# Expert results stored by token: indirect stores, plain loads in the last stage, six tiles summed on TensorE

### Which function is being tuned?

```python
def hier_route(xt, w_coarse, b_coarse, w_fine, b_fine):
    ...
    p_grp, grp = lax.top_k(pc, 1)
    ...
    topv, topi = lax.top_k(pf, TOP_K)                  # TOP_K = 2, both in one group
    topv = topv / jnp.sum(topv, axis=-1, keepdims=True)
    return grp * EXPERTS_PER_GROUP + topi, p_grp * topv

def moe_experts(xt, expert_idx, weights, wg, wu, wd):
    ...
    def expert_block(args):
        xblk, e = args
        return (jax.nn.silu(xblk @ wg[e]) * (xblk @ wu[e])) @ wd[e]
    yb = lax.map(expert_block, (xb, blk_e))
    y = jnp.zeros((T + 1, D), xt.dtype).at[tok_buf].add(yb.reshape(P, D) * w_buf[:, None])
    return y[:T]

hp = h + moe_experts(ht, idx, wts, wg, wu, wd)
y_prompt = rmsnorm(hp, norm_final)                     # and y_sample
```

### What does the change do?

Each expert's page but the last two is now stored by GpSimd with an indirect transfer to `token_rows`: row t for a token's lower expert, row 1088 + t for its upper one. Empty slots get a row number out of bounds and are not written. The row numbers come from VectorE operations added to the routing of every tile, wider list matmuls on TensorE, and one more list matmul. In the last stage SyncE loads both halves of `token_rows` with plain transfers, the upper half once pages 0 to 29 are stored; GpSimd then gathers, over these rows, only those that lie in the pages of the last two experts, with indices out of bounds for all others. The final gain is loaded ahead of the last stage. Six tiles (places 0, 2, 3, 4, 6, 7) are summed on TensorE, the fifth and sixth in the first and second bank pair again. The 17 pages of `token_rows` are cleared beforehand, besides 16 pages as before.

```diff
+    tkd = nc.dram_tensor("token_rows", (2 * T, D), F32).ap()
...
-    ON_PE = TAIL[0:NT - 1:2]
+    ON_PE = [TAIL[i] for i in (0, 2, 3, 4, 6, 7)]
...
 (sync)
+            sp.wait_ge(xturned, 2 * NE)
+            sp.wait_ge(s0, 16 * (LATE // P // 2))
+            sp.wait_ge(s1, 16 * (LATE // P // 2))
+            for i, t in enumerate(TAIL):
+                sp.wait_ge(used, max(rows_at[i][1], spent("u", NE - 2, 1)))
+                sp.dma_start(yb[t][0:rows_of(t), :], tkd[t * P:t * P + rows_of(t), :]).then_inc(yb_in[t], 16)
+            sp.wait_ge(s0, 16 * (LAST // P // 2))
+            sp.wait_ge(s1, 16 * (LAST // P // 2))
+            for i, t in enumerate(TAIL):
+                sp.wait_ge(used, rows_at[NT + i][1])
+                sp.dma_start(ya[t][0:rows_of(t), :], tkd[T + t * P:T + t * P + rows_of(t), :]).then_inc(ya_in[t], 16)
+                if i == 2:
+                    sp.wait_ge(used, spent("d", NE - 2, 0))
+                    sp.dma_start(gf[:, :], io["norm_final"].partition_broadcast(P)).then_inc(norm_in, 16)
...
 (gpsimd)
+            def scatter(n):
+                if n == 0:
+                    pool.wait_ge(rowed, 2)
+                pool.wait_ge(emptied, n + 1)
+                pool.indirect_dma_start(tkd, bass.IndirectOffsetOnAxis(ap=rows[:, n:n + 1], axis=0), ye[n % 2][:, :], None,
+                                        bounds_check=2 * T - 1, oob_is_err=False).then_inc(stored[n % 2], 16)
...
             for i, t in enumerate(TAIL):
                 r = rows_of(t)
-                pool.wait_ge(used, rows_at[NT + i][1])
+                pool.wait_ge(ya_in[t], 16)
                 pool.indirect_dma_start(ya[t][0:r, :], None, ysd,
-                                        bass.IndirectOffsetOnAxis(ap=sidx[0][0:r, t:t + 1], axis=0),
-                                        bounds_check=SLOTS - 1, oob_is_err=False).then_inc(ya_in[t], 16)
+                                        bass.IndirectOffsetOnAxis(ap=lidx[0:r, t:t + 1], axis=0),
+                                        bounds_check=(2 + OVER) * P - 1, oob_is_err=False).then_inc(late_in[t], 16)
...
 (tensor)
-            for t in ON_PE:
+            for t in ON_PE[0:4]:
                 lower(t)
-            for t in ON_PE:
+            for j, t in enumerate(ON_PE):
                 upper(t)
+                if j in (2, 3):
+                    lower(ON_PE[j + 2])
...
 (scalar)
-                act.wait_ge(emptied, n + 1)
-                act.dma_start(ysd[n * P:(n + 1) * P, :], ye[n % 2][:, :]).then_inc(stored[n % 2], 16)
+                if n == NE - 2:
+                    act.wait_ge(emptied, n + 1)
+                    act.dma_start(ysd[0:P, :], ye[n % 2][:, :]).then_inc(s3, 16)
...
 (vector)
+            def row_values(n):
+                R, rows = slice(0, rows_of(n)), rows_of(n)
+                nc.vector.tensor_tensor(turn[R, 0:1], eid[R, n, 0:1], eid[R, n, 1:2], ALU.is_gt)
+                nc.vector.tensor_tensor(turn[R, 1:2], eid[R, n, 1:2], eid[R, n, 0:1], ALU.is_gt)
+                ve.drain()
+                nc.vector.scalar_tensor_tensor(out=rowv[R, :], in0=turn[R, :], scalar=float(T),
+                                               in1=tokg[R, n:n + 1].to_broadcast([rows, 2]), op0=ALU.mult, op1=ALU.add)
+                ve.drain()
+                for k in range(2):
+                    last = nc.vector.tensor_scalar(tokoh[n % 2][R, k, 1, :], oh[R, k, n, :], rowv[R, k:k + 1], None, ALU.mult)
...
```

More of the change, by code:

```diff
@@ L82, in build @@
     htd = nc.dram_tensor("ffn_rows", (T, D), F32).ap()
-    ysd = nc.dram_tensor("expert_rows", (SLOTS, D), F32).ap()
+    ysd = nc.dram_tensor("expert_rows", ((2 + OVER) * P, D), F32).ap()
+    tkd = nc.dram_tensor("token_rows", (2 * T, D), F32).ap()
     slot_tok = nc.dram_tensor("slot_token", (SLOTS + 2 * P, 1), I32).ap()
@@ L1726, in build @@
     nil = at("nil", [P, 256], F32, o5 + 12800)
+    CLEARS = OVER + 2 * T // P
+    assert 2 * T % P == 0
     gate_of = lambda i, g: sg[g] if i <= LEAD else sgx[3 * (i - LEAD - 1) + g]
@@ L1789, in build @@
     f2 = f + 3552 + 4 * OVER * NE
+    flag = at("flag", [P, NT, 2], F32, f2 + 256)
+    below30 = at("below30", [P, NT], F32, f2 + 352)
+    early = at("early", [P, NT], F32, f2 + 416)
+    idxf = at("idxf", [P, NT, 2], F32, f2 + 480)
+    fixa = at("fixa", [P, NT], I32, f2 + 576)
+    tokg = at("tokg", [P, NT], F32, f2 + 704)
+    turn = at("turn", [P, 2], F32, f2 + 768)
+    rowv = at("rowv", [P, 2], F32, f2 + 800)
+    vac = at("vac", [P, NE], F32, f2 + 832)
     ove = at("ove", [P, OVER], I32, f2)
@@ L1793, in build @@
     wfix = at("wfix", [P, NT], F32, f2 + 192)
-    assert OVER <= 16 and f2 + 256 <= CON
+    assert OVER <= 16 and f2 + 960 <= CON
     which = [at("which", [P, 2, P], F32, OS + 49152 + 1024 * i) for i in range(2)]
-    tokoh = [at("tokoh", [P, 2, NE], F32, OS + 51200 + 256 * i) for i in range(2)]
+    tokoh = [at("tokoh", [P, 2, 2, NE], F32, OS + 51200 + 512 * i) for i in range(2)]
     wgd = io["w_e_gate"][0, :, :, :].rearrange("e (p k) n -> e p k n", p=P)
@@ L1820, in build @@
     e0 = OS + 49152
-    xe = [at("xe", [P, D], F32, e0 + 4096 * i) for i in range(2)]
+    xe = [at("xe", [P, D], F32, e0 + 4096 - 4096 * i) for i in range(2)]
     xeh = [at("xeh", [P, KC, P], F32R, e0 + 8192 + 4096 * i) for i in range(2)]
@@ L1828, in build @@
     tcur = at("tcur", [P, 1], I32, f + 288)
+    rows = at("rows", [P, NE], I32, f + 160)
     ye = [at("ye", [P, D], F32, o5 + 4096 * i) for i in range(2)]
@@ L1839, in build @@
     LATE = (NE - NG) * P
+    LAST = (NE - 2) * P
     TAIL = [0, FULL, *range(1, FULL)]
@@ L1855, in build @@
     yb_in = [nc.alloc_semaphore(name=f"lower_rows_in{t}") for t in range(NT)]
+    late_in = [nc.alloc_semaphore(name=f"late_rows_in{t}") for t in range(NT)]
     yo = [at("yo", [P, D], F32, 4096 * i if i < FULL else OS) for i in range(NT)]
@@ L1858, in build @@
     junk = at("junk", [P, D], F32, OS + 8192)
-    ON_PE = TAIL[0:NT - 1:2]
+    ON_PE = [TAIL[i] for i in (0, 2, 3, 4, 6, 7)]
     ON_DVE = [t for t in TAIL if t not in ON_PE]
-    dg = at("dg", [P, len(ON_PE), P], F32, e0 + 24576)
+    dg = [at("dg", [P, P], F32, e0 + 24576 + 512 * j + 2048 * (j >= 4)) for j in range(len(ON_PE))]
     fours = lambda t: t[:, :].rearrange("p (k n) -> p k n", k=4)
@@ L1879, in build @@
                 ctx, "o", "t in g u d turned copied hidden silued mult hturned hcopied down read out passed")
-        norm_in, diagonal, summed, added, inverted, finished, returned, closed, written, part_sum, part_square, eps_added, lowered, fix0, fix1, fixed = sems(
+        norm_in, diagonal, summed, added, inverted, finished, returned, closed, written, part_sum, part_square, eps_added, lowered, fix0, fix1, fixed, rowed, s3 = sems(
             ctx, "z", "norm_in diagonal summed added inverted finished returned closed written part_sum "
-                      "part_square eps_added lowered fix0 fix1 fixed")
-        ctx.held += ya_in + yb_in
+                      "part_square eps_added lowered fix0 fix1 fixed rowed s3")
+        ctx.held += ya_in + yb_in + late_in
         yp = io["out0"].rearrange("b t d -> (b t) d")
@@ L1921, in further @@
                         eng.indirect_dma_start(fx[i % 2][0:r, :], None, ysd,
-                                               bass.IndirectOffsetOnAxis(ap=lidx[0:r, t:t + 1], axis=0),
-                                               bounds_check=SLOTS - 1, oob_is_err=False).then_inc(fix_in[i % 2], 16)
+                                               bass.IndirectOffsetOnAxis(ap=fixa[0:r, t:t + 1], axis=0),
+                                               bounds_check=(2 + OVER) * P - 1, oob_is_err=False).then_inc(fix_in[i % 2], 16)
                 if eng.engine == nc.vector.engine:
@@ L1929, in further @@
                                                        in1=yb[t][0:r, :], op0=ALU.mult, op1=ALU.add).then_inc(fixed, 1)
+                if eng.engine == nc.sync.engine:
+                    eng.wait_ge(written, 1)
+                    eng.dma_start(gf[:, :], io["norm_final"].partition_broadcast(P)).then_inc(norm_in, 16)
                 if eng.engine == nc.tensor.engine:
@@ L1932, in further @@
                     eng.wait_ge(fixed, NT)
+                    eng.wait_ge(norm_in, 32)
         @block.sync
@@ L1970, in _ @@
                 sp.dma_start(half_view(raw[q % RAW], q), half_src(q)).then_inc(loaded[q % RAW], 16)
+            sp.wait_ge(xturned, 2 * NE)
[12 more added lines that the diff above has]
+                    sp.dma_start(gf[:, :], io["norm_final"].partition_broadcast(P)).then_inc(norm_in, 16)
             sp.wait_ge(used, len(halves))
+            sp.wait_ge(norm_in, 16)
             def body(b, e):
@@ L2006, in _ @@
                 pool.wait_ge(branched, 3 * b + 3)
-                dst = ysd[b * P + NE * P:b * P + NE * P + P, :].rearrange("p (a c) -> p a c", c=256)
-                pool.dma_start(dst, nil[:, :].unsqueeze(1).to_broadcast([P, D // 256, 256])).then_inc(cleared, 16)
```

(113 more changed lines are left out.)

1 line of the change is left out of this document (removed).

### What did one profiled run look like?

One profiled execution on the slowest core, in us unless ns is written; L12 is line 12 of the kernel. 1 busy time (PEld: TensorE's weight loads), 2 busy tenths in 40 slices (PEclk: granted clock), 3 DMA queues, 4 the chain that ended last, 5 costly groups with the idle time before them and its releaser, 6 DMA issues.

```text
span 1792.9 us, 25501 instructions
## 1 busy us (share of the span) xinstructions
PE 1750.5 (98%) x10330; PEld 1556.7 (87%) x10330; DVE 1049.5 (59%) x1310; ACT 860.3 (48%) x1093; POOL 117.7 (7%) x130
## 2 busy tenths in 40 slices
PE   8999999999999999999999999989999999999995
PEld 7888888989898899999999988878888888888882
DVE  5347765433354431233243155669898999989886
ACT  4235554232543331221122223257878888888873
POOL 0010000000000020000000000010000100001022
PEclk9999999999999999999999999989999999999997
DMA  5241111111122131212231142189999999999996
GB/s 193 83 121 31 31 33 37 36 47 53 28 71 77 42 104 60 89 60 88 63 108 45 59 168 71 54 309 397 418 414 413 416 416 411 418 408 416 415 393 254
DMA packets 139530, 329.42 MB, mean 184 GB/s; under 512 B 14746, under 2 KB 91414, under 8 KB 114709
## 3 DMA queue, kind: packets, MB, share of 16 engines
q1 hardware_dynamic: 123764, 272.25, 41.1%
q0 software_dynamic: 10896, 38.74, 5.7%
q10 hardware_dynamic: 4752, 16.78, 2.3%
HBM read 285.63 MB, written 39.87 MB: 182 GB/s over the span
## 4 chain that ended last, share of the span: by engine, by line
PE 62%; DMA 1%; issue 1%; DVE 1%; POOL 0%; ACT 0%; DVEq 0%; POOLq 0%; ACTq 0%
PE banks L72 8%; PE banks L70 8%; PE banks L71 8%; PE banks L2236 7%; PE banks L2238 7%; PE banks L2237 6%; PE banks L2262 3%; PE banks L2264 3%; PE banks L2263 3%; PE banks L2115 2%; PE banks L2117 2%; PE banks L2116 2%; PE banks L2222 2%; PE banks L2246 1%; PE banks L2145 1%
## 5 line engine op out<-in xcount | busy, mean ns | idle before, releaser
L2727 DVE TENSOR_TENSOR low<-raw,hig 128x2048 fp32r<-128x2048 f32 x192 | 431.2, 2284 | 57.0 <-ACT hig L2429 54.9
L2429 ACT ACTIVATE hig<-raw 128x2048 fp32r<-128x2048 f32 x192 | 359.1, 1915 | 23.7 <-ACT ye L2502 14.5
L2236 PE MATMUL banks<-hig,xel 128*128 128x512 f32 x512 | 203.1, 397 | 0.0
L2238 PE MATMUL banks<-hig,xeh 128*128 128x512 f32 x512 | 200.2, 391 | 0.0
L2237 PE MATMUL banks<-low,xeh 128*128 128x512 f32 x512 | 199.7, 390 | 0.0
L70 PE MATMUL banks<-xhi,glo 128*128 128x384 f32 (+1 forms) x552 | 180.0, 326 | 1.9 <-PEq L65 1.9
L72 PE MATMUL banks<-xhi,ghi 128*128 128x384 f32 (+1 forms) x552 | 180.1, 326 | 0.0
L71 PE MATMUL banks<-xlo,ghi 128*128 128x384 f32 (+1 forms) x552 | 180.0, 326 | 0.0
L70 PE MATMUL gproj<-xhi,glo 128*128 128x384 f32 (+1 forms) x384 | 130.1, 339 | 0.0
L72 PE MATMUL gproj<-xhi,ghi 128*128 128x384 f32 (+1 forms) x384 | 125.3, 326 | 0.0
L71 PE MATMUL gproj<-xlo,ghi 128*128 128x384 f32 (+1 forms) x384 | 125.2, 326 | 0.0
(11 more groups left out here) (488 smaller groups left out, 3495.1 us busy)
## 6 DMA issues: line engine op xcount, KB each, us to landing
raw<-in_w_e_gate_dram SPq DMA_DIRECT2D x64, 1024.0 KB, 7.9
raw<-in_w_e_up_dram SPq DMA_DIRECT2D x64, 1024.0 KB, 8.2
raw<-in_w_e_down_dram SPq DMA_DIRECT2D x64, 1024.0 KB, 7.5
graw<-in_w_in_dram SPq DMA_DIRECT2D x39, 512.0 KB, 3.8
expert_rows<-ye ACTq DMA_DIRECT2D x31, 512.0 KB, 8.3
xt<-in_x_prompt_dram SPq DMA_DIRECT2D x16, 512.0 KB, 3.7
expert_rows<-nil POOLq DMA_DIRECT2D x16, 512.0 KB, 4.0
braw<-in_w_branch_dram SPq DMA_DIRECT2D x24, 256.0 KB, 3.0
```

What stands on the lines that cost most here:

```text
L2236: nc.tensor.matmul(bank[:, :], xel[n % 2][:, kk, :], wh[:, k, :], start=(kk == 0), stop=False)
L2238: last = nc.tensor.matmul(bank[:, :], xeh[n % 2][:, kk, :], wh[:, k, :], start=False, stop=(kk == KC - 1))
L2429: nc.scalar.activation(hig[q % HI][:, :], raw[q % RAW][:, :], ACT.Copy).then_inc(high, 1)
L2727: nc.vector.tensor_tensor(low[q % RAW][:, :], raw[q % RAW][:, :], hig[q % HI][:, :].bitcast(F32), ALU.subtract).then_inc(lowed, 1)
```

### How long did it take before?

| | |
|---|---|
| median of 3 runs | 1794.68 us |
| the profiled execution | 1794.56 us, span 1792.9 us |
| PE busy | 1750.5 us (98%) |
| DVE busy | 1049.5 us (59%) |
| ACT busy | 860.3 us (48%) |
| POOL busy | 117.7 us (7%) |
| granted TensorE clock, mean | 0.991 |
| chain that ended last | PE 62%, DMA 1%, DVE 1% |
| `expert_rows<-ye`, issued by ACT | x31, 512.0 KB each, 8.3 us to landing |
| DMA rate, slices 29 to 38 of 40 | 393 to 418 GB/s |

### Did it help?

Run time stayed within half a per cent, up by 0.19%.

The changed kernel takes 1798.69 us (median of 12 runs, 1795.15 to 1802.23); the kernel before takes 1794.92 us in the 12 runs beside it (1793.70 to 1798.27). The ratio is 1.0019, 95% interval 1.0011 to 1.0026: slower by 3.4 us by the ratio, by 3.8 us by the medians. The profiled execution took 1800.66 us, its span is 1799.0 us.

A forecast was written before the change was run, and what follows sets the result against it. TensorE was taken to bound the kernel up to the last expert, so only the last stage could shrink: 1.7 us gained there, 0.3 us charged for routing, sum -1.4 us, giving 1793.3 us, range 1789.5 to 1797.0 us.

The forecast's parts named there:

- TensorE bounds the kernel up to the last expert: Up to the last expert: stores moved from ScalarE to GpSimd and smaller writes bring nothing; only the stage from 1758 us can shrink.
- the gathers move few rows, so that the wait for them goes: Last stage, upper rows: TensorE's 3.93 us idle for a gather and ScalarE's 2.80 us wait for the seventh tile's matmuls go.
- the stage's beginning stays: Last stage: TensorE does lower rows of four tiles, 8.80 us, then 1.88 us of upper rows; ScalarE starts at 1768.62 us.
- The 1.7 us to be gained by tiles that come in time: Last stage: seventh tile in place at 1780.0 us instead of 1781.74 us, the end moving by the same 1.7 us.
- The 0.3 us charged for the added routing work: Routing: added VectorE operations cost 0.3 us, most hidden by the first expert's gather waiting 6.95 us for the residual rows' store.
- GpSimd's last gather was to be issued at about 1775 us: Last stage: GpSimd's last gather is issued at about 1775 us, as before, early enough.
- The strongest way to a slower end: VectorE routing work delays the first gather some 3 us, TensorE takes 3.75 us for two tiles; about 1798.5 us; no own chance.

### Why was the prediction wrong?

The kernel was to take 1793.3 us (range 1789.5 to 1797.0 us), 1.4 us less than before. It took 1798.69 us and is slower by 3.4 us (ratio 1.0019, interval 1.0011 to 1.0026), and the main cause is the store of the last expert's page. The change puts nine plain loads of upper rows, 4.5 MB, in front of it. They are issued between 1746.90 and 1753.23 us, on engines that still carry the lower rows. The store then takes 8.00 us to land instead of 2.06. ScalarE and GpSimd wait for it, the first gather of the last stage starts 9.5 us after the last expert matmul instead of 3.6, TensorE idles 4.29 us and comes back at a lower clock. With the upper loads cut to a quarter of their columns (the rest left out of the sums), and nothing else changed, the store was waited for 3.50 us instead of 8.12, and the kernel took 1793.02 us, 5.8 us less than the changed kernel beside it and less than the kernel before.

Point by point:

- That TensorE bounds the kernel up to the last expert, so that the moved stores bring nothing there, was right. An expert takes 17.75 us before and after; the rate of all transfers falls from 414 to 400 GB/s, which fits the empty slots that are no longer stored (by the shapes, 2176 rows fill 32 pages of 128: 0.25 MB less an expert, an estimate of 14 GB/s).
- That the gathers move few rows, so that the wait for them goes, was right for all but the first. They land after 2.9 us instead of 6.1, and TensorE no longer waits ahead of the seventh tile.
- That the stage's beginning stays, with ScalarE's first square at the same distance from the experts, is the step that failed. I read in the kernel before that TensorE's lower rows, not the store and the gather, set ScalarE's first square. In that profile it was so, but barely: the lower rows took 8.80 us at a lowered granted clock (0.73 from 1760 to 1765 us), and the first gather, 7.0 us from issue to landing, was in only 0.3 us before TensorE went on at 1766.70 us. In a second profile of the same last stage, with only the routing changed, the lower rows took 7.10 us at full clock and TensorE waited 0.89 us for the gather. So the store and the gather were on the path or next to it, and the 8.80 us were no fixed length: the changed kernel took 7.11 us. I then took the store's 2.06 us over into the changed kernel, though the change fills the DMA engines at that very time. The first square came 17.5 us after the last expert matmul instead of 12.9: 4.6 us lost. The first gather started 5.9 us later and landed 3.0 us faster (4.0 instead of 7.0 us), so the first upper matmul came 2.8 us later; about 1.9 us more is the lower clock after the idle time (the first tile's upper rows took 3.8 us, not 1.9).
- The 1.7 us to be gained by tiles that come in time were right in size, counted from ScalarE's first square to the end. That part took 22.6 us (22.1 in a second profile) instead of 24.3; with the upper loads cut to a quarter it took 23.0 us. The size is in part luck: the seventh tile's square came 10.9 us after the first instead of 13.1, a gain of 2.2 us, and 0.5 us of it went again behind that square, where nothing was charged.
- The 0.3 us charged for the added routing work can't be measured. With the routing part alone on the kernel before, the time was 1794.67 us against 1795.64 us, ratio 1.0000 (0.9988 to 1.0011).
- GpSimd's last gather was to be issued at about 1775 us; it was 1779.06 us, since all nine follow the late store; it was still early enough.
- The strongest way to a slower end that the prediction gave named VectorE's routing work and a slow TensorE. The slow pace did come, for the first tile, but right after the idle time behind the late store; the reason given was not the one at work, as the routing part alone costs nothing measurable. That its 1798.5 us lies next to the measured 1798.69 us is luck.

The balance of the last stage is 4.6 - 1.7 = 2.9 us lost, near the 3.4 us measured; the 4.6 us are nearly all of the 5.4 us between forecast and result. With the upper loads cut to a quarter it is -1.5 - 1.3 = -2.8 us, near the 2.6 us by which its median lies under the kernel before.

The bytes due in the stretch explain both. From 1736 to 1768 us the DMA engines are full nearly all the time, with the last weights, 4.5 MB of lower and 4.5 MB of upper rows, the gain's 0.5 MB and 1.0 MB of stores. Before, they were 0.33 busy from 1750 to 1755 us, and the upper rows came after the store. The Trainium skill, page "Trainium Kernel Development and Optimization", section "Key Constraints", says that transfers issued from the SyncE, ScalarE and GpSimd queues all run on the same 16 engines and interleave. The trace agrees: the store stands on ScalarE's queue, where only the last pages' stores stand, and still takes 8.00 us beside the loads of SyncE's queue; with those loads cut to a quarter and the same stores ahead of it, it took 3.39 us. How the bytes are shared is not even: the three last stores, 1.0 MB, take from 1754.47 to 1767.56 us, 80 GB/s, while all transfers together move 292 to 419 GB/s.

Was it the order or the amount? The one other order that was tried did not help. With six of the nine upper loads issued only after the store had landed, the store was waited for 5.12 us instead of 8.12, but the gathers took 5.9 us instead of 2.9, and the kernel took 1797.84 us, ratio 1.0016 to the kernel before. Loads issued behind the gathers as well were not tried.

One thing is left open in part. In the four profiles of kernels with the indirect stores (two of the changed kernel, two of its variants), the start of the branch merge, ahead of any changed instruction, came 3.4 to 4.9 us later than in the profile before, 1048.15 to 1049.54 us against 1044.89 us for its end; with the routing part alone it was 1046.66 us. The granted clock goes a long way to account for it: ahead of 630 us, stretches below 1.00 cost by estimate (10 us times what the clock lacked) 5.1 and 3.4 us in the two profiles of the changed kernel, where the merge starts 4.9 and 3.4 us late, 5.1 and 3.4 us in the two variants, where it starts 4.7 and 4.1 us late, and nothing in the profile before. Why the clock fell there in these four profiles is not known. The medians leave no room for such a cost as a rule, because the last stage alone accounts for them within 1 us, and no run was made for it.

### What carries over to other kernels?

Before a transfer is moved "off the path", add up all bytes due in the stretch where it now runs, and look for the small store or gather that something waits for in that stretch: its landing time on engines less than half busy (here 2.06 us) does not hold beside open megabytes (8.00 us), even those of another queue. Here, issuing 3 MB of them just behind the store moved the wait to the next small transfer, the gather, and fewer bytes removed it. An idle stretch of TensorE can be paid twice: the first tile after it ran at half pace here (3.8 us instead of 1.9). And before a stage's beginning is called fixed, look how long the next wait behind the measured one has been over: the first gather was in only 0.3 us early here, so any delay of it counted.

### What did the runs show of the hardware?

- The instruction of an indirect gather costs GpSimd the same when most rows are out of bounds: 0.99 us in the last stage after, 1.00 us before with all rows in bounds. Only the landing is faster, 2.9 us instead of 6.1 at the median, and that holds for engines with few bytes open: with six plain loads open it was 5.9 us.
- Single indirect instructions take far longer than the 1.0 to 1.2 us of most others in the changed kernel, and the longest recur at the same instruction. In all four profiles of kernels with indirect stores, the 22nd expert's gather took 3.15 or 3.16 us and the 18th page's store 6.61 or 6.62 us, with no effect on TensorE; in the two profiles of kernels without them, that gather took less than 1.6 us. The first gather of the last stage is less regular: 3.28 and 2.98 us in these two, 1.04 us in three of the four others, 2.37 us with the quarter loads. The rows of the changed kernel:

```profile
1507.11 1.33 POOL L2079 DMA_INDIRECT token_rows<-ye,rows  x1 [6.01 <-ACT ye L2559]
1517.67 3.15 POOL L2087 DMA_INDIRECT xe<-ffn_rows,toks  x1 [9.23 <-PE banks L2275]
1524.86 6.61 POOL L2079 DMA_INDIRECT token_rows<-ye,rows  x1 [4.04 <-ACT ye L2559]
```

- After TensorE idled 4.29 us the granted clock was 0.56 on average from 1770 to 1775 us, close to the 0.50 that 1.2 GHz of 2.4 GHz is; where it idled less than 1 us at this point, with the quarter loads, it stayed at 1.00. After idling 5.32 and 4.76 us in two other profiles it was 0.74 and 0.51. Idle time alone does not settle it: after 2.3 us idle ahead of the lower rows the clock was 0.73 from 1760 to 1765 us in the kernel before and 1.00 in all five other profiles.
